# A 512-token four-mixer network on one core: the dense blocks beside the last attention woven over its steps as 96 places instead of 108

## The edit

TensorE alone gets another order. It weaves 96 places (16 for each unit) over the 85 job steps, one place for each block. The step that only waits for the split unit now stands right before the unit's first block and takes no place of its own; the step without work is gone. ScalarE and VectorE keep the order of 108 places. Every instruction and every wait of TensorE stays, only their order differs.

```diff
         jobs = sparse_jobs()
-        for s, k in B_ORDER:
+        for s, k in woven(2 * KB * len(BESIDE_JOBS), len(B_JOBS)):
             if s == 0:
-                feature_step_pe(k % FEATURE_STEPS, U[BESIDE_JOBS[k // FEATURE_STEPS]])
+                unit, k = divmod(k, 2 * KB)
+                if k == 0:
+                    feature_step_pe(0, U[BESIDE_JOBS[unit]])
+                feature_step_pe(k + 1, U[BESIDE_JOBS[unit]])
                 continue
             for stage, j in B_JOBS[k]:
```

## The computation

```python
q, k, v, qi, ki, wi, qm, gate = split_cols(x @ b_w_in[j], B_SIZES)
y_mix = dsa_attention(q.reshape(B, T, ATT_HEADS, HEAD_DIM_2), k, v, ...)      # 12 heads of 128, one shared key and value
y_mem = mem_cross_attention(qm, mem_n, w_mkv)                                  # 4 heads of 128, 256 memory tokens
y = jnp.concatenate([y_mix, y_mem], axis=-1) * jax.nn.silu(gate)
x = layer_norm(ALPHA * x + y @ w_out, pg, pb)

def dsa_attention(...):   # inside, for each block of 128 queries
    logits = jnp.einsum('bqhd,bqkd->bqhk', qb, kg) * scale - slopes * dist
    p = jax.nn.softmax(jnp.where(valid, logits, NEG), axis=-1)
    return jnp.einsum('bqhk,bqkd->bqhd', p, vg)
```

## Where the time went without the edit

| what | value |
|---|---|
| median of 3 runs (lowest, highest) | 2070.37 us (2065.64, 2070.49) |
| the profiled execution's own time | 2071.07 us |
| its span | 2069.6 us |
| granted TensorE clock, mean | 0.993 |
| TensorE busy over the span | 2007.2 us (97%) |
| VectorE, ScalarE busy over the span | 57%, 45% |
| 1840 to 1860 us, in the attention: TensorE, VectorE, ScalarE busy of 20 us | 19.47, 15.32, 13.02 |
| 1940 to 1960 us, in the attention: the same | 18.75, 16.71, 14.61 |
| 1980 to 2000 us, in the output projection: the same | 20.00, 9.79, 6.25 |
| chain of waits: TensorE, VectorE, ScalarE | 82%, 12%, 5% |

### One profiled run, no edit

How to read it: one execution, slowest core, us unless ns; L and a number is a source line. 1 busy time by engine, 2 the same in 40 slices (tenths; PEclk the granted TensorE clock), 3 DMA queues, 4 the chain that set the end, 5 groups by cost and what they waited for, 6 DMA issues and landing times.

```text
span 2069.6 us, 25481 instructions
## 1 busy us (share of the span) xinstructions
PE 2007.2 (97%) x10032; PEld 1671.1 (81%) x10032; DVE 1178.9 (57%) x2622; ACT 928.5 (45%) x1926; POOL 229.5 (11%) x185
## 2 busy tenths in 40 slices
PE   7999999999999999999999999999999999999998
PEld 7987788888887877788888888887867887788887
DVE  4526553443235677564344225998986537878744
ACT  5547453443124467454344123357745133356731
POOL 1001010000001000010000001576750100000000
PEclk9999999999999999999999999999999999999999
DMA  5421123222233222222322232222231332211131
GB/s 203 157 82 42 41 92 102 100 85 100 102 102 112 102 72 97 79 92 99 102 102 84 99 114 91 102 82 82 82 112 62 107 117 82 82 44 39 42 122 61
DMA packets 29511, 190.07 MB, mean 92 GB/s; under 512 B 3456, under 2 KB 3728, under 8 KB 8144
## 3 DMA queue, kind: packets, MB, share of 16 engines
q1 hardware_dynamic: 25696, 175.98, 24.8%
q0 software_dynamic: 2544, 10.37, 1.5%
q10 hardware_dynamic: 1152, 2.10, 0.3%
HBM read 184.24 MB, written 4.19 MB: 91 GB/s over the span
## 4 chain that ended last, share of the span: by engine, by line
PE 82%; DVE 12%; ACT 5%; issue 1%; DMA 0%; SPq 0%; DVEq 0%; ACTq 0%
PE bank L432 24%; PE bank L434 23%; PE bank L433 23%; DVE bank L2251 5%; PE bank L1913 1%; PE bank L1901 1%; PE bank L588 1%; ACT WH L375 1%; PE bank L1293 1%; DVE WL L399 1%; PE bank L1906 1%; PE bank L1800 1%; PE bank L1278 1%; DVE WL L404 1%; PE bank L1391 1%
## 5 line engine op out<-in xcount | busy, mean ns | idle before, releaser
L432 PE MATMUL bank<-XH,WH 128*128 128x512 f32 (+2 forms) x1504 | 586.3, 390 | 7.8 <-DVE WL L399 3.8
L434 PE MATMUL bank<-XH,WL 128*128 128x512 f32 (+2 forms) x1504 | 560.0, 372 | 0.0
L433 PE MATMUL bank<-XL,WH 128*128 128x512 f32 (+2 forms) x1504 | 559.7, 372 | 0.0
L432 PEld LDWEIGHTS bank<-XH,WH 128*128 128x128 f32 (+1 forms) x1504 | 282.0, 187 | 68.3 <-issue 13.7
L433 PEld LDWEIGHTS bank<-XL,WH 128*128 128x128 f32 (+1 forms) x1504 | 282.1, 188 | 53.0 <-issue 5.5
L434 PEld LDWEIGHTS bank<-XH,WL 128*128 128x128 f32 (+1 forms) x1504 | 281.8, 187 | 50.2
L404 DVE TENSOR_TENSOR WL<-RAW,WH 128x2048 fp32r<-128x2048 f32 x60 | 137.5, 2292 | 285.0 <-ACT WH L378 284.9
L378 ACT ACTIVATE WH<-RAW 128x2048 fp32r<-128x2048 f32 x81 | 154.8, 1911 | 265.4 <-PE bank L434 265.4
L399 DVE SCALAR_TENSOR_TENSOR WL<-RAW,cols,WH 128x256 fp32r<-128x256 f32 (+2 forms) x456 | 201.6, 512 | 82.3 <-ACT WH L375 82.2
L375 ACT ACTIVATE WH<-RAW,cols 128x256 fp32r<-128x256 f32 (+2 forms) x456 | 200.8, 522 | 43.0 <-PE bank L434 35.5
L2251 DVE SCALAR_TENSOR_TENSOR bank<-conv_in,cols,bank 128x512 f32<-128x512 f32 x290 | 198.1, 748 | 1.1
(11 more groups left out here) (324 smaller groups left out, 3102.5 us busy)
## 6 DMA issues: line engine op xcount, KB each, us to landing
RAW<-weights SPq DMA_DIRECT2D x164, 1024.0 KB, 4.8
row_a<-rows POOLq DMA_DIRECT2D x6, 512.0 KB, 5.0
x_res<-x SPq DMA_DIRECT2D x4, 512.0 KB, 10.8
kv<-mem_park POOLq DMA_DIRECT2D x2, 1024.0 KB, 5.7
out<-x_res ACTq DMA_DIRECT2D x8, 256.0 KB, 2.1
mem_tok<-mem SPq DMA_DIRECT2D x1, 1024.0 KB, 7.0
mem_tok<-mem POOLq DMA_DIRECT2D x1, 1024.0 KB, 5.1
mem_park<-m_keys POOLq DMA_DIRECT2D x2, 512.0 KB, 2.9
```

The costliest lines, as they stand in the source:

```text
L432: pe.matmul(ps, ah, bh, start=first, stop=False)
L433: pe.matmul(ps, ah, bl, start=False, stop=False)
L434: return pe.matmul(ps, al, bh, start=False, stop=last)
```

## Measured

Run time stayed within half a per cent, down by 0.2%.

The changed kernel took 2062.03 us (median of 22 runs, 2060.97 to 2067.27). The kernel before, run beside it, took 2066.85 us (median of 22 runs, 2064.49 to 2070.72). The ratio is 0.998, 95% interval 0.9974 to 0.9987: 0.2% less, or 2.7 to 5.4 us. At like clock the change is thus worth 3.8 and 3.3 us. The three times known ahead of the result had two of three at the upper end.

The account below looks back on a forecast made before the run. The prediction took TensorE to bound the kernel in the attention, so only its idle time could be won. Waits of -4.6 us plus 1.0 us staying gave -3.6 us: 2070.4 - 3.6 = 2066.8 us, range 2062.8 to 2070.6.

Parts of the forecast that it names:

- only TensorE's idle time could be won: In the attention, TensorE is busy for 18.7 to 20 of every 20 us, so only its idle time can be won.
- more alternation between blocks and job steps costs nothing: A block between attention job steps costs 0.70 us, three passes at 0.23 us, as anywhere; more alternation adds nothing.
- job steps follow one another with no block at each of the five inner borders: At each inner border between units, two or three job steps follow one another with no block between them.
- A saving of 3.6 us: In the attention, on the path to the output projection: -4.6 + 1.0 = -3.6 us.
- three kinds of wait, 4.6 us: TensorE's waits before the turning, 3.1 + 1.0 + 0.5 = 4.6 us in six waits, about one for each border.
- let 1.0 us stay: Of the six waits before the turning most would go and about 1 us stay, above all at the gate's border.
- At the gate it expected 0.55 us to stay: At the gate's border, where ScalarE also loads a table, 1.25 - 0.70 leaves 0.55 us of wait.
- Single blocks suffice elsewhere: The blocks put at the borders come out of pairs elsewhere, where single blocks already suffice without waits.
- The predicted 2066.8 us, 2062.8 to 2070.6: Whole kernel: 2070.4 - 3.6 = 2066.8 us; chance 0.88 of lying within 0.3%.
- ScalarE would stand at its copies and make the kernel slower: ScalarE stands at six copies, its job work comes late; 4.6 us become 7.2 us, 2073.0 us; slower by over 0.3%: 0.04.

## Looking back

### Why the predicted saving came, and the predicted time did not

**The main cause.** The dense products run beside the attention in units of 16 blocks, woven between the steps of the attention jobs. TensorE bounds this attention, and what it lost there was idle time at the five inner borders of units, where two things met. Its own order had two places without a block, so that job steps stood closer together. And ScalarE's order had, at the same spot, its two copies of the finished features (1.07 us), at the last border, where the features are the gate's, behind a table load of 1.28 us, ahead of the copy of an attention output whose bank TensorE wanted next for its turning (the transpose of a later job's weights). The change fills the gaps: TensorE's waits in the attention fall from 4.9 to 1.7 us, those for ScalarE's output copy from 4.1 to 0.3 us, and the distance from the first index matmul to the output projection falls from 278.41 to 274.83 us. That is 3.6 of the 3.8 us by which the two profiled spans differ. With the gaps only moved to the middle of the units, away from the copies, the distance fell by 2.4 us (ratio 0.9978, 0.9969 to 0.9987). With TensorE's gaps left and ScalarE's copies moved on by four places it fell by 2.5 us (0.9976, 0.9965 to 0.9986). With the gaps twice as long it rose by 5.2 us (1.0018, 1.0007 to 1.003). So most of the waits need both, the gap and the copies. Neither is quite free alone: the moved copies made TensorE wait 0.99 us at one place where it had a block, and with the longer gaps 1.5 us of the 3.2 us of added waits were for VectorE.

**That only TensorE's idle time could be won: right.** Its busy time is 2007.2 us before and 2006.6 us after.

**That more alternation between blocks and job steps costs nothing: right.** The block between scores and next output was priced at 0.70 us by its distance in the trace, and although the changed order has seven more such places, no busy time was added. The shown duration of the first pass after a job step is longer (0.47 to 0.80 us instead of 0.39), but that is overlap in the picture of pipelined matmuls, not time.

**That job steps follow one another with no block at each of the five inner borders: right at four.** At the first border one of the steps around the gap has no work, and a block does stand between the output at 1832.07 us and the next one at 1833.74 us. The turning behind it still waited 0.44 us for ScalarE's output copy, which came behind the two feature copies. The change puts a second block there, and that wait is gone as well.

**A saving of 3.6 us: right in the sum, with terms that offset, which is in part luck.** The prediction took three kinds of wait, 4.6 us, as border waits and let 1.0 us stay, above all at the gate.
- One of them, 0.53 us for VectorE, lies at no border. It stands at the same place in both kernels (1846.24 us before, 1845.41 after). The border waits were 4.35 us: 0.44, 1.00, 0.91, 0.29 + 0.46, 1.25. All but the 0.29 us were for ScalarE's output copy, the 1.00 us too, although its row names VectorE: that turning starts 0.14 us after the end of the copy, as the others do.
- At the gate it expected 0.55 us to stay, as 1.25 less one block of 0.70. Nothing stayed. There are two added blocks, one on each side of the job step: the one ahead gives ScalarE a start of 0.66 us, the one behind covers 0.70 us, together more than 1.25. Of all border waits 0.29 us is left.
- "Single blocks suffice elsewhere" was not quite so. At two places where a pair of blocks became a single one, TensorE now reaches the turning before VectorE has divided the weights of that job, behind its 0.69 us quarter of the split. The timeline of TensorE in the kernel after shows them:

```profile
1890.98 0.66 PE L1906 MATMUL bank<-const,Sd 128*128 128x128 f32 x4 [0.32 <-DVE Sd L1960]
...
1914.62 0.66 PE L1906 MATMUL bank<-const,Sd 128*128 128x128 f32 x4 [0.53 <-DVE Sd L1960]
```

So 0.85 us of the 4.06 us won at the borders is given back: -4.35 + 0.29 + 0.85 = -3.2 us in the waits. The other 0.35 us of the 3.58 us stands in TensorE's busy time over the same distance (273.44 us before, 273.09 us after). A wait also breaks the overlap of neighbouring matmuls: in the kernel before, from an output to the turning behind it is 1.86 us at the gate (1956.88 to 1958.74) and 0.44 us for the same two instructions without a wait (1946.84 to 1947.28), which is 1.42 us for a wait listed with 1.25 us. The kernel after has three waits fewer; at 0.17 us each that is an estimate of 0.5 us, of the size of the 0.35 us, and no run isolates it.

**The predicted 2066.8 us, 2062.8 to 2070.6: wrong, by its starting point.** The step that failed is the 2070.4 us from which the saving was subtracted. It is 2070.37 us, the median of three times of which two lay at the upper end of what this kernel shows. The kernel before has a median of 2066.85 us in 22 runs, and 2066.85 - 3.6 is 2063.2 us; measured were 2062.03. Of the 4.8 us between the predicted 2066.8 and the measured time 3.5 are the starting point. The other 1.2 us is that the two medians do not stand at the same clock: 12 of the 22 runs of the kernel after lie within about 1 us of the time that goes with its high clock, 2061.5 us, but only 9 of the 22 of the kernel before within 1 us of its own, 2064.8 us, so that the median before falls between its two times. At like clock the kernels differ by 3.8 us (0.993: 2070.3 and 2066.5) and 3.3 us (0.996 to 0.997: 2064.8 and 2061.5), which is the predicted saving. The range had 4 us below its centre, but that was also to hold what was not known of the change. The profile before already had stretches at less than full clock and a mean clock of 0.993, though only other executions show that this is its low level. The windows below are of the kernel before and then of the run in which ScalarE's copies came four places later, whose mean clock was 0.998 (us, TensorE busy, ..., granted clock):

```profile
84.00:92.00 8.00, 8.00 (x36) 7.61 (x37) 1.68 (x3) 0.88 (x2) 0.00 (x0) 0.79 0.41 136
220.00:240.00 20.00, 16.64 (x96) 14.13 (x95) 7.95 (x30) 9.46 (x30) 3.15 (x8) 0.91 0.00 0
280.00:290.00 10.00, 8.10 (x57) 7.90 (x57) 7.58 (x17) 5.13 (x11) 2.29 (x4) 0.86 0.37 105
```

```profile
84.00:92.00 8.00, 8.00 (x45) 7.75 (x45) 2.10 (x4) 1.31 (x3) 0.00 (x0) 1.00 0.45 160
220.00:240.00 20.00, 17.52 (x101) 14.71 (x102) 6.90 (x23) 8.49 (x26) 2.94 (x7) 1.00 0.01 1
280.00:290.00 10.00, 8.59 (x73) 8.59 (x74) 5.26 (x10) 3.46 (x5) 1.17 (x3) 1.00 0.51 159
```

Both kernels have the same code up to the last attention, and yet its first index matmul starts at 1697.07 us in one execution and at 1688.35 us in the other.

**That ScalarE would stand at its copies and make the kernel slower: did not come.** TensorE now finishes a unit's second group just ahead of ScalarE's place for the copies. Yet in the kernel after ScalarE starts all five pairs of copies at the inner borders with no idle time before them (at the gate the table load starts at 1953.01 us, the instruction before it ends at 1952.99 us), and TensorE's wait for ScalarE's output copy fell from 4.1 to 0.3 us.

**What stays open.** The median fell by 4.8 us, the distance in the traces by 3.6. The interval of the ratio (2.7 to 5.4 us) holds the latter, and so do the 3.3 to 3.8 us at like clock. Why more runs of the kernel after were at the higher clock, or whether that is chance, no run shows. Whether the kernel before now and then also loses clock behind a border wait, as the kernel with the longer gaps did behind its wait of 1.94 us, no trace of it shows.

### What to carry to other kernels

When two engines walk one interleaved order, look for places of the order that are empty for the engine that bounds the stage, and at what the other engine does there: a short gap is cheap until it meets a burst of the other's work, and then filling the gap won back 3.6 us here, and moving the gap or the burst 2.4 to 2.5 us. Do not take the releaser that a row names for the cause before the distance from that instruction's end agrees with other waits of the kind. Count the work added on both sides of the wait, and look at what else leaned on the work that is taken from elsewhere. And before a change of a few microseconds is forecast as an absolute time, ask how far executions of the same kernel lie apart, and at which of their levels the baseline was taken.

### What the runs showed of the hardware

- A wait of TensorE of 1.94 us was followed by a granted clock of 0.53 over the next 2 us, passes of 0.43 us instead of 0.23, and a loss of 1.55 us. So a wait cost nearly twice its own length. A wait of 1.25 us at the same place of the kernel before was followed by full-speed blocks (0.23 us a pass). The Trainium skill, "TensorE: Matmul & The Clock Gate", section "Part 1: The HAM clock gate", has TensorE fall from 2.4 to 1.2 GHz when it has been idle; the traces agree as to the two levels.
- The table load took 1.28 us, and the copy behind it started 1.30 us after the load did (1956.04 to 1957.34). The Trainium skill, "ScalarE: Activation LUTs", section "What ACT_TABLE_LOAD costs", gives 1283 ns, which agrees, and a drain of 1380 ns more for a switch, which does not show in this trace: the load starts at 1956.04 us, right behind an instruction that ends at 1956.03 us.
- Two executions of the same code up to that point were 8.7 us apart after 1.69 ms, with the mean granted clock at 0.993 in one and 0.998 in the other.
